# The sum of squares over each head of a layer kernel, computed from a rounded high part and a low part

## The chip, the cores and the metric

The kernel runs on one core of a Trainium2 chip. The metric is the device time of one execution in microseconds (us).

## What is computed

A first layer (attention over a dilated band in 16 heads, and a gated linear recurrence, HGRN2, in 8 heads in both directions) and two second layers (retention in 6 heads, differential attention in 4 heads, a recurrent unit on 768 channels) are applied to 512 positions of 2048 channels. All of it is float32. Every layer multiplies a normalized input with a wide weight matrix, mixes the heads, multiplies with an output matrix and adds a normalized residual. The change touches one step of the heads, the normalization of a head's output over its 128 channels:

```python
def rms_norm(x, g=None):
    x32 = x.astype(jnp.float32)
    y = x32 * lax.rsqrt(jnp.mean(x32 * x32, axis=-1, keepdims=True) + EPS)
...
o_hg = rmsnorm(o_fw + o_bw, g_hg).reshape(B, S, HG_W)                     # 8 HGRN2 heads
ret_out = rms_norm(ro).reshape(B, S, RET_W) * jax.nn.silu(rg)              # 6 heads, 2 layers
diff_out = (rms_norm(do, diff_subln_g[l]) * (1.0 - lam_init)) ...          # 4 heads, 2 layers
```

## The kernel before

Everything is held transposed: 128 channels on the partitions, 512 positions along them. A weight tile is 16 blocks of 128 x 128; the 242 tiles of the stream are numbered in the order in which TensorE (PE) takes them. The large products are made to float32 accuracy out of three products of rounded operands (fp32r): a weight is split into a rounded high part (ScalarE, `high`, L683) and a low part, weight minus high (GpSimd, shown as POOL, `low_parts`, L235), an activation likewise into `UH` and `UL`, and PE multiplies high with high, high with low and low with high (`quarter`, L287). Matrices of the heads' own work (scores, values, sums) are multiplied as plain float32.

The order of the work is written out by hand. `step` (one for each engine, L582 on PE, L867 on ScalarE, L1491 on VectorE, shown as DVE) takes four weight tiles in 16 places p = 0 to 15. On PE a place is one quarter of a tile, 12 products, and behind it the piece of head work that the head's schedule puts there (`hg_work` L396, `ret_work` L491, `dif_work` L562). On ScalarE a place is the split of the quarter that comes into the freed buffer, then head work; on VectorE a place is what has become due of the finished tile, then head work. So each engine works down a list of its own, in order, and semaphores tie them together: `w_free` (PE has finished a quarter), `z_free` (a PSUM bank is read), and one pair or more for each piece of head work. In VectorE's places 3 and 7 of the retention and differential-attention steps, `rotated` (L1263) comes ahead of the head work of the place: it waits for the last quarter of the tile, then multiplies the bank with the cosine row (L1269) and the parts of 64 or 32 partitions with the sine row (L1273, two or four instructions), and adds (L1277).

The sum over a head's channels runs over three engines, each at a place of its list:

- HGRN2 head (8 times): PE has made the head's output in the bank OB at place 13 (L436); ScalarE squares it into a row of `work` at its place 13 (L760); PE multiplies ones with that row at place 14, behind the quarter (`sum_rows`, L351, called at L439); ScalarE takes the inverse root at place 14 (L707, L709) and VectorE scales at place 15 (L1365, L1368). VectorE prepares the next head at its place 14 (`hg_prepare`, L1285, five instructions L1291 to L1297), then takes the tile of its place 15 out of the bank (`rstd_mul`, L1241).
- Retention head (12 times): PE output at place 6 (L506), ScalarE's square at place 6 (L819), PE's sum at place 8 (L510), VectorE scales at place 8 (L1453, L1455). VectorE's place 7 holds `rotated` and no head work. In 10 of the 12 the rotation is by halves of 64 partitions, in the other two (the sixth head of each layer) by 32.
- Differential head (8 times): PE output at place 4 of the following step (L546), ScalarE's square there (L834), PE's sum at place 5 (L560, from `GROUPED`), VectorE reads scores at place 4 (L1473) and scales at place 5 (L1460). The last head of each layer has no following step: its square is taken by ScalarE at L1194, its sum by PE at L671, its scaling by VectorE at L1840, between the low parts of the output product's operand (`low`, L1567, of `low_tile`, L1562).

A float32 product is shown in the trace as two PE instructions, so `sum_rows`' one call gives "x2".

Of the kernel before, what the change touches and what calls it, by code (L numbers as in the profile page):

```python
# [30 lines left out]
P = 128  # L31
# [82 lines left out]
def build(nc, wt, xT, pT, pos1, pos2, par1, par2, dlam, gw, cst, idn, masks, bias, dec, cmask, out):  # L114
    ctx = ExitStack()
    with ctx:
# [19 lines left out]
        W = sb("work", [P, ROWS, S])  # L136
        work_at = nc.sbuf_base - ROWS * S * 4
        XW = nc.alloc_sbuf_tensor_at("next_weights", [P, 16, S], F32R, offset=work_at + E_ROW * S * 4)
        XV = nc.alloc_sbuf_tensor_at("out_weights", [P, 8, S], F32R, offset=work_at + X_ROW * S * 4)
        MSK = sb("level_masks", [P, 8, P], U8)  # L140
        ONES = sb("ones", [P, P])
        IDN = sb("identity", [P, P])
        PR1 = sb("params_1", [P, PAR1])
        PR2 = sb("params_2", [P, LAYERS, PAR2])
# [141 lines left out]
        def _(pe):  # L286
# [64 lines left out]
            def sum_rows(src, bank, wait, done):  # L351

                pe.wait_ge(*wait)
                pe.matmul(bank[:], ONES[:], src, start=True, stop=True).then_inc(sem(done), 1)

            def sum_rows_last(n):

                pe.wait_ge(sem("sq_used"), PRIMED + n + 15)
                pe.matmul(OB[:], ONES[:], row(ACC), start=True, stop=False)
                pe.wait_ge(sem("sq_ready"), n + 16)  # L360
                pe.matmul(OB[:], ONES[:], row(SQ1), start=False, stop=True).then_inc(sem("sq_used"), 1)

# [33 lines left out]
            def hg_work(j, p):  # L396

                if p == 1:
                    turn_v(row(VT), (sem("z_free"), j * 4 + (T_HG + 4 - T_HGG)), "hv_turned")
                    pe.wait_ge(sem("x8_free"), PRIMED + j)  # L400
                    for n in range(3):
                        mm = small_level(j, n, SC[0], n)
                    mm.then_inc(sem("lv_done"), 1)
                if p == 5:
                    pe.wait_ge(sem("cmp_free"), PRIMED + j * 2)
                    for n in range(3, 6):
                        small_level(j, n, SC[1], n - 3)
                    pe.wait_ge(sem("dia_free"), PRIMED + j)
                    half_level(j, 6).then_inc(sem("lv_done"), 1)
                if p == 7:  # L410
                    half_level(j, 7).then_inc(sem("lv_done"), 1)
                if p == 9:
                    pe.wait_ge(sem("qk_ready"), j * 5 + 4)
                    pe.wait_ge(sem("cmp_free"), PRIMED + j * 2 + 1)
                    for c in range(4):
                        kk = row(KB if c % 2 else KF)[:, c * P:(c + 1) * P]
                        d = c ^ 1
                        qq = row(QF if d % 2 else QB)[:, d * P:(d + 1) * P]
                        mm = pe.matmul(SC[0][:, c * P:(c + 1) * P], kk, qq, start=True, stop=True)  # L419
                    mm.then_inc(sem("lv_done"), 1)  # L420
                if p == 11:
                    pe.wait_ge(sem("qk_ready"), j * 5 + 5)
                    pe.wait_ge(sem("hvn_ready"), j + 1)
                    pe.wait_ge(sem("hro_ready"), PRIMED + j)
                    for c in range(4):
                        bank = TP[c // 2]
                        kk = row(KF if c < 2 else KB)[:, c * P:(c + 1) * P]
                        qq = row(QF)[:, 256:512] if c < 2 else row(QB)[:, 0:256]
                        mm = pe.matmul(bank[:, (c % 2) * 256:(c % 2) * 256 + 256], kk, qq, start=True, stop=True)
                    mm.then_inc(sem("lv_done"), 1)  # L430
                if p == 13:
                    pe.wait_ge(sem("at_ready"), j + 1)
                    pe.wait_ge(sem("x9_free"), j + 1)
                    pe.wait_ge(sem("hg_done"), PRIMED + j)
                    for c in range(4):
                        mm = pe.matmul(OB[:], row(HVN)[:, c * P:(c + 1) * P], row(AT + c), start=(c == 0), stop=(c == 3))  # L436
                    mm.then_inc(sem("hav_done"), 1)
                if p == 14:
                    sum_rows(row(HSQ), TP[1], (sem("hsq_ready"), j + 1), "hss_done")  # L439

            def att_scores(j, a):

# [48 lines left out]
            def ret_work(j, p, b):  # L491
# [15 lines left out]
                                       start=(c == 0), stop=(c == 3), skip_group_check=True)  # L507
                    mm.then_inc(sem("rav_done"), 1)
                if p == 8:
                    sum_rows(row(NRO), TP[1], (sem("rsq_ready"), j + 1), "rss_done")  # L510
                if p == 9:

                    pe.wait_ge(sem("ra_ready"), PRIMED + j * 4 + 4)
# [43 lines left out]

            def dif_sums(j):

                sum_rows(row(NRO), TP[1], (sem("dsq_ready"), j + 1), "dss_done")  # L560

            def dif_work(j, p, late=None):  # L562

# [118 lines left out]
        def _(act):  # L682
# [28 lines left out]
            def sigmoid(r, done):  # L711
# [4 lines left out]
                act.drain()  # L716
                act.activation(row(r), row(r), ACT.Exp, scale=-1.0).then_inc(sem(done), 1)  # L717

            def gate_sigmoid(n):

                act.wait_ge(sem("g_bounded"), n + 1)
                sigmoid(TM, "gexp")
# [15 lines left out]
            def hg_work(j, p):  # L738
                if p <= 2:
                    hg_copies(j, p + 2)  # L740
                if p == 2:
                    hg_copies(j, 5)
                if p == 1:
                    act.wait_ge(sem("hav_done"), PRIMED + j)
                    act.wait_ge(sem("hv_turned"), j + 1)
                    copy(row(HVN), TP[0][:], "hvn_ready")
                if p == 7:
                    act.wait_ge(sem("lv_done"), j * 5 + 3)
                    copy(view(AT, 0, [[S + P, 4], [1, P]]), VB[:].rearrange("p (c t) -> p c t", c=4), "dia_free")
                if p == 9:  # L750
                    act.wait_ge(sem("lv_done"), j * 5 + 4)
                    copy(view(AT, P, [[2 * S + 2 * P, 2], [S - P, 2], [1, P]]),
                         SC[0][:].rearrange("p (a b t) -> p a b t", a=2, b=2), "x8_free")
                if p == 11:
                    act.wait_ge(sem("lv_done"), j * 5 + 5)
                    copy(view(AT, 256, [[S, 2], [1, 256]]), TP[0][:].rearrange("p (a t) -> p a t", a=2))
                    copy(view(AT + 2, 0, [[S, 2], [1, 256]]), TP[1][:].rearrange("p (a t) -> p a t", a=2), "x9_free")
                if p == 13:
                    act.wait_ge(sem("hav_done"), PRIMED + j + 1)
                    act.activation(row(HSQ), OB[:], ACT.Square).then_inc(sem("hsq_ready"), 1)  # L760
                if p == 14:
                    act.wait_ge(sem("hg_done"), PRIMED + j)
                    inv_root(TP[1], row(HRO), P, (sem("hss_done"), j + 1), "hro_ready")
# [26 lines left out]
            def ret_work(j, p, load=None, b=None, cl=None):  # L790
# [25 lines left out]
                if p == 6:  # L816
                    act.wait_ge(sem("ret_done"), PRIMED + j)
                    act.wait_ge(sem("rav_done"), PRIMED + j + 1)
                    act.activation(row(NRO), OB[:], ACT.Square).then_inc(sem("rsq_ready"), 1)  # L819
                if p == 8:  # L820
                    inv_root(TP[1], row(NRO), P, (sem("rss_done"), j + 1), "rro_ready")

# [7 lines left out]
            def dif_squares(j):  # L830

                act.wait_ge(sem("dif_done"), PRIMED + j)
                act.wait_ge(sem("dav_done"), PRIMED + j * 4 + 4)
                act.activation(row(NRO), OB[:], ACT.Square).then_inc(sem("dsq_ready"), 1)  # L834

            def dif_root(j):

# [392 lines left out]
        def _(v):  # L1230
# [48 lines left out]
            def take_heads(done):  # L1279
# [2 lines left out]
                v.tensor_copy(row(QT), row(QN))  # L1282
                v.tensor_copy(row(KTR), row(KN)).then_inc(sem(done), 1)

            def hg_prepare(j):  # L1285

                v.drain()
# [52 lines left out]
            def hg_work(j, p):  # L1340
# [14 lines left out]
                if p == 9:  # L1355
                    products(j, 8)
                    v.wait_ge(sem("dia_free"), PRIMED + j + 1)
                    for g in range(4):
                        a = W[32 * g:32 * g + 32]
                        dst = bass.AP(a.tensor, a.offset + AT * S + 32 * g, [a.ap[0], [S + P, 4], [1, 32]])  # L1360
                        i = v.tensor_copy(dst, row(AC)[32 * g:32 * g + 32, 0:P].rearrange("p (c t) -> p c t", c=4))
                    i.then_inc(sem("at_ready"), 1)
                if p == 15:
                    v.wait_ge(sem("hro_ready"), PRIMED + j + 1)
                    v.tensor_tensor(row(HTMP), OB[:], row(HRO), ALU.mult)  # L1365
# [76 lines left out]
            def ret_work(j, p, m=None):  # L1442
                lru_work(j, p, m)
                if 1 <= p <= 4:
                    c = p - 1
                    if c == 0:
                        v.wait_ge(sem("dec_loaded"), j * 16 + 16)
                    v.wait_ge(sem("rs_done"), j * 4 + c + 1)
                    v.tensor_tensor(view(0, RA[c], [[1, S - c * P]]), SC[c % 2][:, 0:S - c * P], row(DEC)[:, 0:S - c * P],
                                    ALU.mult).then_inc(sem("ra_ready"), 1)  # L1450
                if p == 8:
                    v.wait_ge(sem("rro_ready"), j + 1)
                    v.tensor_tensor(row(NRO), OB[:], row(NRO), ALU.mult)  # L1453
# [11 lines left out]
            def dif_work(j, p, m=None, late=None):  # L1465

                at = GROUPED
                if p in at["scores"]:
                    a = at["scores"][p]
                    w = (a + 1) * P  # L1470
# [330 lines left out]
            for l in range(LAYERS):  # L1801
# [34 lines left out]
                     late=l * DIF_HEADS + DIF_HEADS - 2)  # L1836
                lru_gate(Tile(T_L2 + R_LG + 4, (PER_LAYER, l)), gl + 14, 4)

                low(l * 32 + 64, MIX[:], b=8)
                dif_out(l * DIF_HEADS + DIF_HEADS - 1, 9)  # L1840
                low(l * 32 + 64, MIX[:], a=8, b=12)
# [133 lines left out]
```

## Time and profile before

| | |
|---|---|
| three runs, us | 3123.7, 3124.75, 3125.0 (median 3124.75) |
| span of the profiled execution, us | 3121.8 |
| own time of the profiled execution | not listed apart; the median run is 2.95 us above the span |
| TensorE weight load busy | 2410.3 us (77%) |
| VectorE busy | 1641.8 us (53%) |
| ScalarE busy | 1227.8 us (39%) |
| GpSimd busy | 1316.8 us (42%) |
| mean granted clock of TensorE | 0.992 of full |

The span is the time between the first and the last instruction of the profiled execution. Busy shares of engines that work side by side do not add up. A row of a timeline gives the start in us from the span's start, the time it took in us, the engine, the line of the kernel, the operation with what it writes and reads, its size, and how many instructions are merged in the row; brackets at the end give the engine's idle time just before and the instruction that ended it. A matmul's record reaches past the start of the next one, since matmuls are pipelined; so distances between starts are what counts on PE.

### The profile page before, as it was taken

What the parts mean: (1) busy time and instruction counts of PE and PEld (TensorE: products, weight loads), DVE (VectorE), ACT (ScalarE), POOL (GpSimd) and SP (SyncE); (2) the same over time, 40 slices, a digit from 0 to 9 for tenths busy, and PEclk for the clock granted to TensorE, in tenths of its full rate; (3) what the DMA queues carried; (4) which work ended last, traced back from release to release, by engine and by line L of the source; (5) the groups of instructions that cost most, each with busy time, mean ns of one, the idle gap of its engine ahead of it and who ended that gap; (6) DMA issues with size and microseconds to landing.
All of it is one profiled execution on the core that took longest, in us unless ns stands there. A gap on an engine that the chain in (4) does not pass through costs nothing.

```text
span 3121.8 us, 44761 instructions
## 1 busy us (share of the span) xinstructions
PE 3041.7 (97%) x15518; PEld 2410.3 (77%) x15518; DVE 1641.8 (53%) x2261; ACT 1227.8 (39%) x2164; POOL 1316.8 (42%) x1006
## 2 busy tenths in 40 slices
PE   8999999999999999999999999999999999999997
PEld 6877778777777787777777777788777777777886
DVE  5377666554554414657565664461275646645412
ACT  6445444333334333444233333453332333334532
POOL 4444344333334244452434344444534434443444
PEclk9999999999999999999999999999999999999998
DMA  6222212222222323233322222233342222222322
GB/s 240 103 84 98 81 69 82 79 73 76 74 74 81 122 94 135 95 109 121 128 71 97 76 81 84 79 114 129 108 160 90 85 88 81 85 81 81 145 98 94
DMA packets 60872, 307.70 MB, mean 99 GB/s; under 512 B 5712, under 2 KB 6096, under 8 KB 29520
## 3 DMA queue, kind: packets, MB, share of 16 engines
q1 hardware_dynamic: 38224, 259.54, 23.2%
q10 hardware_dynamic: 22528, 46.60, 4.3%
q8 instruction: 71, 1.16, 0.2%
q14 instruction: 49, 0.40, 0.0%
HBM read 287.77 MB, written 18.35 MB: 98 GB/s over the span
## 4 chain that ended last, share of the span: by engine, by line
PE 48%; issue 27%; POOL 14%; DVE 7%; DVEq 2%; ACT 1%; POOLq 0%; DMA 0%; ACTq 0%; SPq 0%
PE z L302 37%; POOL w_low L239 13%; DVE work L1428 2%; DVEq L1510 1%; DVE work L1417 1%; PE z L318 1%; PE turned L302 1%; PE scores L526 1%; PE scores L499 1%; PE o_bank L506 1%; DVE work L1579 1%; PE scores L302 1%; PE scores L536 1%; PE o_bank L546 1%; PE v_bank L335 1%
## 5 line engine op out<-in xcount | busy, mean ns | idle before, releaser
L239 POOL TENSOR_TENSOR w_low<-w_raw,w_high 128x512 fp32r<-128x512 f32 x932 | 1256.0, 1352 | 1785.0 <-ACT w_high L688 1778.3
L302 PE MATMUL z<-u_high,w_high 128*128 128x512 f32 x3408 | 1371.7, 402 | 2.9 <-POOL w_low L239 2.2
L302 PE MATMUL z<-u_high,w_low 128*128 128x512 f32 x3408 | 1329.0, 390 | 0.0
L302 PE MATMUL z<-u_low,w_high 128*128 128x512 f32 x3408 | 1327.7, 390 | 0.0
L688 ACT ACTIVATE w_high<-w_raw 128x512 fp32r<-128x512 f32 x928 | 578.5, 629 | 1275.1 <-PE z L302 1177.4
L302 PEld LDWEIGHTS z<-u_high,w_high 128*128 128x128 f32 x3408 | 640.1, 188 | 149.2 <-issue 16.9
L302 PEld LDWEIGHTS z<-u_low,w_high 128*128 128x128 f32 x3408 | 640.3, 188 | 143.7 <-issue 14.4
L302 PEld LDWEIGHTS z<-u_high,w_low 128*128 128x128 f32 x3408 | 639.6, 188 | 136.1
L1579 DVE TENSOR_TENSOR work<-work 128x512 f32<-128x512 f32 x87 | 99.7, 1146 | 363.8 <-ACT work L935 350.6
L1241 DVE TENSOR_TENSOR work<-z,work 128x512 f32<-128x512 f32 x110 | 76.1, 692 | 166.1 <-PE z L302 145.1
L1269 DVE SCALAR_TENSOR_TENSOR work<-z,work 128x512 f32<-128x512 f32 x56 | 38.7, 692 | 188.9 <-PE z L302 188.3
L1273 DVE SCALAR_TENSOR_TENSOR work<-z,work 32x512 f32<-32x512 f32 (+1 forms) x176 | 120.9, 687 | 2.4
L713 ACT ACTIVATE work<-work 128x512 f32<-128x512 f32 x72 | 45.5, 632 | 138.2 <-DVE work L1253 90.9
L318 PE MATMUL z<-u_high,next_weights 128*128 128x512 f32 x192 | 71.9, 416 | 20.8 <-DVE u_low L1564 13.2
L700 ACT ACTIVATE work<-turned 128x512 f32<-128x512 f32 (+2 forms) x100 | 53.4, 542 | 64.3 <-PE turned L471 42.5
L1313 DVE TENSOR_TENSOR work<-work 128x512 f32<-128x512 f32 x64 | 64.0, 1000 | 19.0 <-PE scores L419 7.2
L1260 DVE TENSOR_TENSOR mixed<-work 128x512 f32<-128x512 f32 (+1 forms) x35 | 24.3, 694 | 85.5 <-ACT work L717 85.5
L1277 DVE TENSOR_TENSOR work<-work 128x512 f32<-128x512 f32 x56 | 64.1, 1144 | 5.6 <-issue 0.6
L318 PEld LDWEIGHTS z<-u_high,next_weights 128*128 128x128 f32 x192 | 38.6, 201 | 34.6 <-issue 22.6
L1428 DVE SCALAR_TENSOR_TENSOR work<-work 128x512 f32<-128x512 f32 x72 | 61.2, 850 | 5.7 <-issue 0.4
L1390 DVE CUSTOM_DVE_ANT_0 work<-scores,work 128x512 f32<-128x512 f32 x64 | 41.7, 689 | 34.7 <-PE scores L447 26.1
L700 ACT ACTIVATE work<-work 128x512 f32<-128x512 f32 x80 | 48.8, 647 | 24.9 <-DVE work L1313 20.3
(265 smaller groups left out, 3106.9 us busy)
## 6 DMA issues: line engine op xcount, KB each, us to landing
w_raw<-in_wt SPq DMA_DIRECT2D x241, 1024.0 KB, 4.8
out_hT<-work ACTq DMA_DIRECT2D x8, 1024.0 KB, 7.6
work<-out_hT ACTq DMA_DIRECT2D x8, 1024.0 KB, 10.3
work<-in_xT SPq DMA_DIRECT2D x4, 1024.0 KB, 17.9
e_scratch<-work ACTq DMA_DIRECT2D x1, 4096.0 KB, 19.5
work<-in_xT ACTq DMA_DIRECT2D x4, 1024.0 KB, 10.5
work<-in_gw ACTq DMA_DIRECT2D x2, 1792.0 KB, 10.0
work<-in_dec ACTq DMA_DIRECT2D x12, 256.0 KB, 2.6
```

Source lines behind the costliest of these rows:

```text
L239: pool.tensor_tensor(WL[:, 4 * q:4 * q + 4, :], RAW[:, t.odd, 512 * q:512 * q + 512].rearrange("p (k c) -> p k c", k=4), WH[:, 4 * q:4 * q ...
L302: mm = pe.matmul(bank[:], w[:, k, :], u[:, k, :], start=(k == 0 and n == 0), stop=(k == KT - 1 and n == 2))
L318: mm = pe.matmul(bank[:], w[x], u[:, k, :], start=(k == 0 and n == 0), stop=(k == KT - 1 and n == 2))
L688: act.activation(WH[:, 4 * q:4 * q + 4, :], RAW[:, n.odd, 512 * q:512 * q + 512].rearrange("p (k c) -> p k c", k=4), ACT.Copy).then_inc(se ...
L700: i = act.activation(dst, src, ACT.Copy, **kw)
L713: act.activation(row(r), row(r), ACT.Exp, scale=-1.0)
L1241: v.tensor_tensor(dst, (Z[t.odd] if bank is None else bank)[:], row(RSTD), ALU.mult).then_inc(sem("z_free"), 1)
L1273: i = v.scalar_tensor_tensor(out=row(TM)[o:o + half], in0=z[x:x + half, :], scalar=-scale if first else scale, in1=row(sin)[o:o + half], o ...
L1277: v.tensor_tensor(row(dst), row(dst), row(TM), ALU.add)
L1313: i = v.tensor_tensor(x, x, y, ALU.mult)
L1428: v.scalar_tensor_tensor(out=R_, in0=R_, scalar=-1.0 / f, in1=TB, op0=ALU.add, op1=ALU.mult)
L1579: i = v.tensor_tensor(row(ACC), row(ACC), row(SQ0 + s), ALU.add)
```

## The change

In the three places a head's square is now taken twice by ScalarE, once in float32 into the row as before and once rounded (fp32r) into a new buffer SUM_HIGH; VectorE subtracts the rounded one from the row, in place; PE multiplies ones with the rounded part and then with the low part, both as fp32r products, into the same bank. PE now waits for VectorE's semaphore in place of ScalarE's. VectorE's subtraction stands at place 13 (HGRN2), behind `rotated` at place 7 (retention), first of all in place 5 (differential), and ahead of `low` for the last differential head.

```diff
+        WR = nc.alloc_sbuf_tensor_at("work_rounded", [P, ROWS, S], F32R, offset=work_at)
+        SUM_HIGH = sb("sum_high", [P, S], F32R)
...
+            def sum_parts(r, bank, wait, done):
+
+                pe.wait_ge(*wait)
+                pe.matmul(bank[:], ONES[:].bitcast(F32R), SUM_HIGH[:], start=True, stop=False)
+                pe.matmul(bank[:], ONES[:].bitcast(F32R), WR[:, r, :], start=False, stop=True).then_inc(sem(done), 1)
...
                 if p == 14:
-                    sum_rows(row(HSQ), TP[1], (sem("hsq_ready"), j + 1), "hss_done")
+                    sum_parts(HSQ, TP[1], (sem("hsq_low"), j + 1), "hss_done")
...
                 if p == 8:
-                    sum_rows(row(NRO), TP[1], (sem("rsq_ready"), j + 1), "rss_done")
+                    sum_parts(NRO, TP[1], (sem("rsq_low"), j + 1), "rss_done")
...
-                sum_rows(row(NRO), TP[1], (sem("dsq_ready"), j + 1), "dss_done")
+                sum_parts(NRO, TP[1], (sem("dsq_low"), j + 1), "dss_done")
...
+            def head_squares(r, done):
+
+                act.activation(row(r), OB[:], ACT.Square)
+                act.activation(SUM_HIGH[:], OB[:], ACT.Square).then_inc(sem(done), 1)
...
-                    act.activation(row(HSQ), OB[:], ACT.Square).then_inc(sem("hsq_ready"), 1)
+                    head_squares(HSQ, "hsq_ready")
...
-                    act.activation(row(NRO), OB[:], ACT.Square).then_inc(sem("rsq_ready"), 1)
+                    head_squares(NRO, "rsq_ready")
...
-                act.activation(row(NRO), OB[:], ACT.Square).then_inc(sem("dsq_ready"), 1)
+                head_squares(NRO, "dsq_ready")
...
+            def low_squares(r, wait, done):
+
+                v.wait_ge(*wait)
+                v.tensor_tensor(WR[:, r, :], row(r), SUM_HIGH[:].bitcast(F32), ALU.subtract).then_inc(sem(done), 1)
...
+                if p == 13:
+                    low_squares(HSQ, (sem("hsq_ready"), j + 1), "hsq_low")
                 if p == 15:
                     v.wait_ge(sem("hro_ready"), PRIMED + j + 1)
...
+                if p == 7:
+                    low_squares(NRO, (sem("rsq_ready"), j + 1), "rsq_low")
                 if p == 8:
                     v.wait_ge(sem("rro_ready"), j + 1)
...
                 at = GROUPED
+                if late is not None and p == at["sums"]:
+                    low_squares(NRO, (sem("dsq_ready"), late + 1), "dsq_low")
                 if p in at["scores"]:
...
+                low_squares(NRO, (sem("dsq_ready"), l * DIF_HEADS + DIF_HEADS), "dsq_low")
                 low(l * 32 + 64, MIX[:], b=8)
```

## Rows read from the trace of the kernel before

**Rows 1.** The page, busy time of each engine, its share and instructions.
```profile
PE 3041.7 (97%) x15518; PEld 2410.3 (77%) x15518; DVE 1641.8 (53%) x2261; ACT 1227.8 (39%) x2164; POOL 1316.8 (42%) x1006
```
**Rows 2.** Waits of PE: who for whom, us in total, times, longest.
```profile
PE scores L381 <- ACT work L700: 3.5, 3, 1.4
```
**Rows 3.** Timeline of PE, first HGRN2 head, around the sum.
```profile
222.48 0.39 PE L302 MATMUL z<-u_high,w_low 128*128 128x512 f32 x1
222.71 1.02 PE L354 MATMUL turned<-work,ones 128*128 128x512 f32 x2
...
223.80 0.40 PE L302 MATMUL z<-u_low,w_high 128*128 128x512 f32 x1
```
**Rows 4.** Timeline where PE's fp32r products wait for a subtraction of VectorE.
```profile
1050.85 0.69 DVE L1562 TENSOR_TENSOR u_low<-mixed,u_high 128x512 fp32r<-128x512 f32 x1 [0.70 <-ACT u_high L700]
...
1051.60 0.50 PE L335 MATMUL z<-u_high,out_weights 128*128 128x512 f32 x1 [0.58 <-DVE u_low L1562]
...
1052.40 0.40 PE L335 MATMUL z<-u_high,w_high 128*128 128x512 f32 x1
```
**Rows 5.** Timeline, a retention head rotated by 64: VectorE, then PE.
```profile
1604.09 0.69 DVE L1269 SCALAR_TENSOR_TENSOR work<-z,work 128x512 f32<-128x512 f32 x1 [10.06 <-PE z L302]
...
1606.27 0.69 DVE L1277 TENSOR_TENSOR work<-work 128x512 f32<-128x512 f32 x1
...
1606.61 1.02 PE L354 MATMUL turned<-work,ones 128*128 128x512 f32 x2
...
1607.70 0.40 PE L302 MATMUL z<-u_low,w_high 128*128 128x512 f32 x1
```
**Rows 6.** Timeline, the retention head rotated by 32.
```profile
1821.59 1.02 PE L354 MATMUL turned<-work,ones 128*128 128x512 f32 x2
...
1822.55 1.30 POOL L239 TENSOR_TENSOR w_low<-w_raw,w_high 128x512 fp32r<-128x512 f32 x1 [1.42 <-ACT w_high L688]
...
1822.65 1.75 DVE L1277 TENSOR_TENSOR work<-work 128x512 f32<-128x512 f32 x1
1824.52 0.69 DVE L1453 TENSOR_TENSOR work<-o_bank,work 128x512 f32<-128x512 f32 x1
```
**Rows 7.** Timeline, third HGRN2 head: VectorE, ScalarE's square, PE's sum.
```profile
328.69 1.28 DVE L1291 TENSOR_SCALAR work<-work 128x512 f32<-128x512 f32 x1 [0.17 <-issue]
...
333.57 0.60 ACT L760 ACTIVATE work<-o_bank 128x512 f32<-128x512 f32 x1 [2.80 <-PE o_bank L436]
...
336.11 1.02 PE L354 MATMUL turned<-work,ones 128*128 128x512 f32 x2
...
339.93 0.69 DVE L1241 TENSOR_TENSOR work<-z,work 128x512 f32<-128x512 f32 x1 [6.23 <-PE z L302]
```
**Rows 8.** Timeline, first differential head: VectorE's last score read, PE's sum.
```profile
1914.53 0.09 DVE L1473 DVE_READ_ACCUMULATOR2_ANT small<- 128x1 f32 x1
...
1915.39 1.02 PE L354 MATMUL turned<-work,ones 128*128 128x512 f32 x2
```
**Rows 9.** Timeline, third differential head: PE, VectorE, GpSimd.
```profile
2019.53 1.02 PE L354 MATMUL turned<-work,ones 128*128 128x512 f32 x2
...
2020.32 0.08 DVE L1473 DVE_READ_ACCUMULATOR2_ANT small<- 128x1 f32 x1
...
2020.50 1.30 POOL L239 TENSOR_TENSOR w_low<-w_raw,w_high 128x512 fp32r<-128x512 f32 x1 [1.67 <-ACT w_high L688]
```
**Rows 10.** Timeline, last differential head of a layer: square, GpSimd, sum.
```profile
2071.16 0.58 ACT L834 ACTIVATE work<-o_bank 128x512 f32<-128x512 f32 x1
...
2071.33 1.51 POOL L239 TENSOR_TENSOR w_low<-w_raw,w_high 128x512 fp32r<-128x512 f32 x1 [0.19 <-ACT w_high L688]
...
2072.31 1.02 PE L354 MATMUL turned<-work,ones 128*128 128x512 f32 x2
```
**Rows 11.** One stretch: us, busy (x) of PE, PEld, DVE, ACT, POOL, PEclk, DMA share, GB/s.
```profile
1410.00:1416.00 6.00, 5.93 (x15) 4.72 (x16) 5.78 (x8) 1.61 (x3) 0.00 (x0) 0.54 0.00 0
```
**Rows 12.** Timeline of PE at the start of that stretch.
```profile
1410.07 0.76 PE L318 MATMUL z<-u_high,next_weights 128*128 128x512 f32 x1 [5.11 <-DVE u_low L1564]
```

## The prediction

> **What bounds the kernel now.** I read the busy shares first: PE is busy 97% of the span, the others 39 to 53% [rows 1]. So a microsecond taken out of PE's list is a microsecond won, as long as nobody else becomes late, and a microsecond for which PE has to stand is one lost. The table of PE's waits comes second: what it shows in the heads' work is small, and one entry bears on this change, the small levels of an HGRN2 head, which wait for a copy of ScalarE in three of the eight heads already [rows 2]. Last comes the timeline around each of the 28 sums (8 HGRN2, 12 retention, 8 differential), since the change makes a chain of three engines out of one of two there, and what counts is who has arrived when PE reaches the sum. The pattern repeats to 0.1 us within each kind, so one site of each kind is shown.
>
> **The product itself.** In the first head a product starts at 222.48, the sum at 222.71, and the second product behind the sum at 223.80 [rows 3]. Undisturbed products are 0.23 apart (222.48 to 222.71). From 222.48 to 223.80 is 1.32; two pitches of 0.23 would be there without the sum; so the float32 sum costs 0.86. Two fp32r products cost two pitches, 0.46. Gain 0.40 a sum, 28 x 0.40 = 11.2 us if PE never waits. For two more records of PE and nothing else this would be the whole story.
>
> **The price of a wait.** Where PE's fp32r products wait for a subtraction of VectorE, that one ran from 1050.85 for 0.69, to 1051.54; the first product started at 1051.60 and the fourth at 1052.40 [rows 4]. The same subtraction, same shapes, is added here, so its duration is 0.69. Let the end of the low part be E. PE's two sum products and one of the main stream come first, and the fourth, which is the second of the main stream, starts at E + 0.86. Against this I set the old start of the same product, 1.09 after the sum's (222.71 to 223.80) [rows 3].
>
> **Retention, rotation by 64 (10 sites).** VectorE's place 7 begins with the rotation of the tile that PE finished 2.5 us before the sum; VectorE has idled 10.06 us for it and starts at 1604.09 [rows 5]. It ends with the addition at 1606.27 + 0.69 = 1606.96. The low part stands behind it in the list, though both squares are out long before. Between the addition and the next instruction of the following piece of work lie 0.12 (1822.65 + 1.75 to 1824.52) [rows 6]. So the low part runs 1607.08 to 1607.77, and the second product behind the sum starts at 1607.77 + 0.86 = 1608.63 in place of 1607.70 [rows 5]: +0.93 each, the 0.40 already in it. PE stands from about 1606.5 on. Ten sites: +9.3.
>
> **Retention, rotation by 32 (2 sites).** Four sine instructions in place of two put the addition at 1822.65, and there it takes 1.75 in place of 0.69, since GpSimd began its own subtraction at 1822.55 and held on for 1.30 [rows 6]. It ends at 1824.40, the low part runs 1824.52 to 1825.21, and the product starts at 1826.07. The old one is at 1821.59 + 1.09 = 1822.68. +3.39 each, two sites +6.8. GpSimd's subtraction there is of a quarter ahead of the sum, so PE's standing does not move it.
>
> **Differential, first two heads of each layer (4 sites).** VectorE's last score read ends at 1914.62 [rows 8]; low part 1914.74 to 1915.43 with the same gap; product at 1916.29 against 1915.39 + 1.09 = 1916.48. -0.19 each, in all -0.8.
>
> **Differential, third head (2 sites).** Here VectorE is busy with a gate and reads the scores until 2020.40, when PE would have begun the sum already, at 2019.53. GpSimd begins at 2020.50 [rows 9], within 0.02 of where the gap of 0.12 puts the low part. If VectorE is first, the product starts at 2020.52 + 0.69 + 0.86 = 2022.07 against 2020.62, +1.45; if GpSimd is first, at 2020.50 + 1.30 + 0.69 + 0.86 = 2023.35, +2.73. Neither row decides; I take the middle, +2.1, and keep both ends. Two sites: +4.2. The rule that makes the two ends is one of the Trainium skill, SBUF — State Buffer, in what it says of the shared port pair: VectorE with two SBUF inputs and GpSimd exclude each other for a whole instruction. The 1.75 agrees with it.
>
> **Differential, last head (2 sites).** Both squares end by 2071.16 + 2 x 0.60 = 2072.36, the 0.60 being the square's duration [rows 7, 10]; GpSimd holds on until 2071.33 + 1.51 = 2072.84. Low part 2072.84 to 2073.53, product at 2074.39 against 2072.31 + 1.09 = 2073.40: +1.0 each, +2.0. The lows of the output operand start 1 us later; PE needs them only when the rest of the last quarters is through, so I count nothing for it.
>
> **HGRN2 (8 sites).** The square starts at 333.57, the sum at 336.11 [rows 7]. Two squares at 0.60 in a row and 0.69 for the low part give 335.5, and PE loads its ones one pitch ahead of the sum, at 335.88. In time, 0.4 to spare. The 0.40 is won here, but the place has a queue behind it: VectorE used to prepare the next head from 328.69 until 333.70 (339.93 less 6.23 idle) [rows 7], ahead of the square; now it stands at place 13 first. From 335.6, five instructions in 5.0 (or 3.4 without what GpSimd blocked) end between 339.0 and 340.6. PE's tile, which VectorE takes next, is ready at 339.93 - 0.40 = 339.53. So VectorE is between 0.5 early and 1.1 late; the middle is 0.3 late, and this is the chain that ends in the copy for which PE waits in three heads already [rows 2]. I let the five heads of the loop keep 0.1 each, the first two (angles of the rotation tables are behind the low part too) nothing, the last one, with no head to prepare, 0.4. In all -0.9; ends -3.2 and +2.
>
> ScalarE's extra square (28 x 0.60) and its queue, the splits of weights, cost nothing: it idles 2.80 before the square in rows 7. VectorE's 28 x 0.69 is counted only where it makes PE late. SyncE's queue and the DMAs are not touched. The inverse root and the scaling behind each sum shift with PE.
>
> **Sum:** 9.3 + 6.8 - 0.8 + 4.2 + 2.0 - 0.9 = +20.6 on a span of 3121.8, so 3142.4; with the 2.95 between span and median run, 3145.3 us, +0.66%. The change saves PE 11.2 us of work and makes it stand for about 32.
>
> **Rivals.**
> (a) *The low parts are in time and PE gains.* Then the time is 3124.75 - 11.2 = 3113.5. The mechanism is VectorE's place 7: the squares are out before VectorE's idle time ends at 1604.09, so a low part taken in that idle time would cost nothing. It decides at the point where the low part ends by 1606.4; the list puts it behind the rotation, 1.4 later. For it speaks the idle 10.06 [rows 5], against it the order of the list, which an in-order engine cannot change. 4%.
> (b) *Late, but by less, within noise.* If the waits that PE has behind these heads took most of it back, or the wake-up were free, about 3129. Against: those waits hang on gates that PE itself starts after the sum, so they move along. 5%.
> (c) *The clock falls.* At the two retention heads by 32 PE stands 3.7 us at a stretch (1821.6, where the sum was, to 1825.3). After a wait of 5.11 [rows 12] the granted clock was 0.54 in the next 6 us, near the lower level of 1.2 GHz [rows 11], which cost 0.46 x 6 = 2.8 us. Twice that: 3145.3 + 5.5 = 3150.8. For it: the kind of wait; against: it is shorter, and PE had been busy without a break ahead of it. The Trainium skill (TensorE: Matmul & The Clock Gate, Part 1) says of the gate, too, that an idle array is throttled to the lower clock; the two rows agree. 10%.
> (d) *HGRN2 becomes bound by VectorE.* If its preparation ends at the late end, 0.7 is lost in each of seven heads rather than kept: 3150. 6%, and part of the range.
> (e) *The sum is no cheaper in fp32r than I read.* Then PE loses 11.2 more, 3156. Against it stand the same shapes at a pitch of 0.23. 1%.
> My forecast, with its own small spread, has 74%.
>
> **The numbers.** A measurement of this kernel can tell about 0.2% (6 us) from no change. The likeliest case is the sum, 3145.3. Low end: the third heads unblocked (-1.3), HGRN2 keeping its whole gain (-2.3), gaps of 0.12 that are not there (-2): 3139.7, rounded to 3139. High end: third heads blocked (+1.3) and either the clock or HGRN2: 3152. Faster by over 0.2%: 0.04. Within: 0.05. Slower: 0.91.
>
> **What would show it.** Right: in PE's waits a new entry, sum for VectorE's low part, 20 times (12 retention, 4 of the differential beyond 0.4 us, 4 hardly), about 1.5 us each at the rotation by 64 and 3.7 at that by 32, none in the HGRN2 heads; low parts of 0.69; starts behind the retention sums 0.93 later; the entry of rows 2 longer than 3.5. Wrong: no waits at place 8 of retention, a low part ahead of L1277, a sum product longer than two pitches, or a PEclk below 1.00 around 1830.

## The result and the profile after

The change made the kernel slower: 3152.8 us (median of four runs, 3151.7 to 3156.3) against 3124.25 us (3123.7 to 3125.0); the ratio is 1.0094, with a 95% interval of 1.0081 to 1.0107. The forecast was 3145.3, with a range that ended at 3152. The direction was right, and so were the waits at the retention and differential sums; 7.5 us of the growth were not in the sum.

The page of the changed kernel, its first rows:

```profile
span 3149.9 us, 44817 instructions
...
PE 3041.9 (97%) x15518; PEld 2414.0 (77%) x15518; DVE 1655.2 (53%) x2289; ACT 1239.1 (39%) x2192; POOL 1314.4 (42%) x1006
```

Beside [rows 1] PE's busy time is the same and VectorE and ScalarE have 28 instructions more each. The span has grown by 28.1 us, about as much as PE's idle time. That PE's busy time is equal hides two things: 28 cheaper sums take some 11 us off it, and something else puts as much on, of which the clock (below) is a part. The waits of PE tell who made it stand (who for whom, us in total, times, longest):

```profile
PE turned L361 <- DVE work_rounded L1301: 23.6, 16, 3.4
...
PE scores L389 <- ACT work L708: 6.1, 7, 2.0
PE turned L374 <- DVE work L1296: 4.2, 10, 1.6
```

L361 is the first rounded product of a sum, L1301 the subtraction; this entry is new. L389 is L381 of before: 3.5 us in 3 places have become 6.1 in 7 [rows 2].

**A retention head, rotation by 64** (timeline; answers to [rows 5]):

```profile
1610.96 0.69 DVE L1290 TENSOR_TENSOR work<-work 128x512 f32<-128x512 f32 x1
...
1611.73 0.69 DVE L1301 TENSOR_TENSOR work_rounded<-work,sum_high 128x512 fp32r<-128x512 f32 x1
...
1612.48 0.50 PE L361 MATMUL turned<-sum_high,ones 128*128 128x512 f32 x1 [1.02 <-DVE work_rounded L1301]
...
1613.28 0.40 PE L304 MATMUL z<-u_low,w_high 128*128 128x512 f32 x1
```

The rotation's addition (L1290) ends at 1611.65, the low part at 1612.42, and PE starts 0.06 later. The second product of the main stream is at 1613.28; the last one ahead of the sum was at 1611.07, so the two are 2.21 apart, against 1.32 before [rows 3, 5]: +0.89, where +0.93 was forecast.

**Laid side by side.** All figures are us. The starts of PE's last product ahead of each sum and of its second one behind it, in both traces, split the growth of the span. "At the sums" is what happens between these two products; "between" is all else.

| part | forecast | measured |
|---|---|---|
| retention sums, ten by 64 and two by 32 | +16.1 | +16.0 (0.88 to 1.24; 3.45 and 3.30) |
| differential sums: four first, two third, two last | -0.8, +4.2, +2.0 | -0.9, +4.6, +1.7 |
| HGRN2: at the eight sums | -3.2 | -3.3 |
| HGRN2: between them | +2.3 | +5.4 |
| between, all other parts of the kernel | 0 | +4.6 |
| all | +20.6 | +28.1 |

**The third differential head** of the two layers shows both orders of VectorE and GpSimd that stood in the forecast. First layer, then second:

```profile
2033.91 1.26 POOL L241 TENSOR_TENSOR w_low<-w_raw,w_high 128x512 fp32r<-128x512 f32 x1 [1.40 <-ACT w_high L696]
...
2034.17 1.54 DVE L1301 TENSOR_TENSOR work_rounded<-work,sum_high 128x512 fp32r<-128x512 f32 x1
...
2035.77 0.80 PE L361 MATMUL turned<-sum_high,ones 128*128 128x512 f32 x1 [2.67 <-DVE work_rounded L1301]
...
2896.85 1.84 POOL L241 TENSOR_TENSOR w_low<-w_raw,w_high 128x512 fp32r<-128x512 f32 x1 [1.68 <-ACT w_high L696]
2896.86 0.69 DVE L1301 TENSOR_TENSOR work_rounded<-work,sum_high 128x512 fp32r<-128x512 f32 x1
...
2897.60 0.50 PE L361 MATMUL turned<-sum_high,ones 128*128 128x512 f32 x1 [1.55 <-DVE work_rounded L1301]
```

In the first layer GpSimd had begun 0.26 earlier, and the subtraction took 1.54. In the second both began at the same time; VectorE's took its 0.69 and GpSimd's was drawn out to 1.84. One waits for the other, as the Trainium skill says of the port pair that the two share (SBUF — State Buffer, two separate sides). PE waited 2.67 and 1.55. The second product came 3.18 and 1.42 later than before, where the forecast had 2.73 and 1.45. The first is beyond its end because the clock was low by then (PE's product took 0.80 and not 0.50); in e2, below, the same wait of 2.67 without that gave +2.54.

**The clock** is what the sum lacked. Stretches behind the first HGRN2 head (us; busy and count of PE, PEld, DVE, ACT, POOL; then PEclk, the granted clock as a share of the full 2.4 GHz; DMA share; GB/s):

```profile
228.00:234.00 6.00, 5.02 (x86) 4.03 (x84) 5.38 (x6) 3.64 (x7) 2.65 (x2) 1.00 0.36 125
234.00:238.00 4.00, 2.95 (x40) 2.47 (x41) 3.56 (x7) 2.93 (x6) 1.31 (x1) 0.82 0.36 150
238.00:242.00 4.00, 4.00 (x15) 3.14 (x15) 2.44 (x5) 1.68 (x3) 1.18 (x1) 0.76 0.00 0
```

A wait of 2.03 us at the small levels of the next head (L389) ends at 235.05. Behind it the granted clock is at its lower level, 1.2 GHz, for a while, and 0.18 x 4 + 0.24 x 4 = 1.7 us of full clock are missing. In the kernel before, PEclk is 1.00 here. The same 1.7 is missing at 294 to 298, 1834 to 1838 and 2034 to 2040, so four falls are new, 6.8 us. (The records of the clock put three of them 0.6 to 1.5 us behind the end of the wait, and the one at 2035 0.4 ahead of it.) Summed over the whole span, 29.9 us of full clock are missing after and 23.7 before; the last low stretch of the kernel happens to be 0.6 shorter.

In time a fall costs somewhat less than what is missing. The two retention heads by 32 had the same wait of 3.43; with the work up to the next head's sum, the one in the first layer, where the clock fell, cost 1.6 more than the one in the second, where it did not (a longer wait at L374 taken off). The first HGRN2 head, with waits of 2.02 to 2.03 in both, cost 2.09 behind the sum here and 0.67 in e2, where its clock stayed up: 1.4. So the four falls are about 6 of the 7.5 us.

### The profile page after: what moved, and what is told of

Read it like the earlier page. It is cut to its first block, busy times and chain, and to the rows that moved or that the text cites. A ratio compares the mean times of both kernels' runs of the same rounds, so it can differ in the third digit from the quotient of the medians.

```text
span 3149.9 us, 44817 instructions
## 1 busy us (share of the span) xinstructions
PE 3041.9 (97%) x15518; PEld 2414.0 (77%) x15518; DVE 1655.2 (53%) x2289; ACT 1239.1 (39%) x2192; POOL 1314.4 (42%) x1006
## 4 chain that ended last, share of the span: by engine, by line
issue 60%; POOL 32%; PE 6%; POOLq 1%; DMA 1%; ACT 1%; DVE 0%; DVEq 0%; ACTq 0%; SPq 0%
POOL w_low L241 31%; PE z L304 5%; DMA w_raw<-in_wt 1%; POOLq L240 1%; POOL next_weights L249 0%; PE scores L304 0%; PE v_bank L337 0%; PE z L337 0%; ACT u_high L708 0%; DVE mixed L1617 0%; POOLq L275 0%; POOLq L263 0%; POOLq L116 0%; ACT w_high L696 0%; DVEq L1886 0%
## 5 line engine op out<-in xcount | busy, mean ns | idle before, releaser
L1290 DVE TENSOR_TENSOR work<-work 128x512 f32<-128x512 f32 x56 | 64.4, 1150 | 5.5 <-issue 0.4
```

The source lines that it names most:

```text
L1290: v.tensor_tensor(row(dst), row(dst), row(TM), ALU.add)
```

## The experiments

Each group of kernels (e1 to e4, e5 to e8, e9 and e10) ran on one chip beside the kernel before, whose medians were 3123.35, 3123.59 and 3123.58 us in the three groups. So a kernel is compared with another group's, the change's among them, by what each adds to its own kernel before; the change adds 28.5. A site is one of the 28 sums; "stands at -0.41" means that the second product behind it comes 0.41 us sooner after the last one ahead of it than in the kernel before.

**e1: no low part.**

```diff
-                pe.matmul(bank[:], ONES[:].bitcast(F32R), WR[:, r, :], start=False, stop=True).then_inc(sem(done), 1)
+                pe.matmul(bank[:], ONES[:].bitcast(F32R), SUM_HIGH[:], start=False, stop=True).then_inc(sem(done), 1)
...
-                if p == 7:
-                    low_squares(NRO, (sem("rsq_ready"), j + 1), "rsq_low")
```

The other three calls of low_squares are gone in the same way, and PE waits for ScalarE's semaphores (hsq_ready, rsq_ready, dsq_ready).

> This kernel leaves the low part out: both rounded products read the rounded squares, PE waits for ScalarE's second square, and VectorE subtracts nothing. If the loss is the lateness of the low part (my theory), the 28 sums keep their 0.41 us each and nothing stands: 3124.3 - 28 x 0.41 = 3112.8 us, no wait at the sums, and the waits at the small levels of HGRN2 back at some 3.5 us. If instead ScalarE's second square (0.5 us, 28 times, ahead of weight splits) or the rounded products themselves cost the time, it stays above 3124. If HGRN2 cannot use an earlier sum whatever VectorE does, 3.3 us of the gain are missing: 3116.

Measured: 3114.3 us, 0.9968 of before (0.9956 to 0.9980). No wait at the sums is left in the table; 26 of the 28 sites stand at -0.41 to -0.42, those of the last differential head of the two layers at -0.35 and -0.19. So neither the rounded products nor the second square makes the loss at the sums. But behind the first two HGRN2 heads nothing had changed: waits of 2.02 and 1.90, and the clock down behind both, though VectorE had no low part to do:

```profile
235.08 0.46 PE L389 MATMUL scores<-work 128*32 128x32 f32 x32 [2.02 <-ACT work L708]
...
293.93 0.46 PE L389 MATMUL scores<-work 128*32 128x32 f32 x32 [1.90 <-ACT work L708]
...
568.17 0.46 PE L389 MATMUL scores<-work 128*32 128x32 f32 x32 [0.74 <-ACT work L708]
```

In the loop's heads the four waits of 0.22 to 0.24 that the changed kernel has were gone, and the one at 568 was back at 0.74.

**e2: the retention low part ahead of the rotation.**

```diff
-                if p == 7:
-                    low_squares(NRO, (sem("rsq_ready"), j + 1), "rsq_low")
...
                 for p in range(16):
                     s, q = divmod(p, 4)
+                    if work == "ret" and p == 7:
+                        low_squares(NRO, (sem("rsq_ready"), j + 1), "rsq_low")
                     if rot is not None:
```

> The change with VectorE's low part of the retention heads ahead of the rotation in place 7. Theory of order: ten sites go from +0.89 to -0.41 and two from +3.4 to -0.41, 13.0 + 7.6 = 20.6 us less, and the fallen clock behind the first of the long waits (1.7) is gone with it: 3152.8 - 20.6 - 1.7 = 3130.5, between 3129 and 3132.5. Rival, that the subtraction is late because VectorE is simply short of time in these heads: the rotation and all behind it are 0.8 later and PE waits elsewhere, mostly where it turns v behind the step, so less than half of it comes back: above 3142.

Measured: 3127.8 us, 1.0013 of before (1.0004 to 1.0022): +4.4, which is 24.1 less than the change and somewhat below the expected 3129 to 3132.5; the runs spread from 3125.8 to 3132.1, and the traced one is among the slowest. All twelve retention sites stand at -0.41 to -0.42. The timeline of the second head, VectorE's then PE's, shows why:

```profile
1604.15 0.69 DVE L1301 TENSOR_TENSOR work_rounded<-work,sum_high 128x512 fp32r<-128x512 f32 x1 [8.49 <-ACT sum_high L730]
1605.72 0.69 DVE L1282 SCALAR_TENSOR_TENSOR work<-z,work 128x512 f32<-128x512 f32 x1 [0.88 <-PE z L304]
...
1608.24 0.39 PE L361 MATMUL turned<-sum_high,ones 128*128 128x512 f32 x1
1608.46 0.39 PE L362 MATMUL turned<-work_rounded,ones 128*128 128x512 f32 x1
```

The low part lies in VectorE's idle time, which is left with 0.88 us behind it. The same twelve instructions at another place of the list move the kernel by 24 of the 28.5 us that the change cost. It was not a shortage of VectorE. In this trace the clock stayed up behind the first HGRN2 head (wait 2.02) and fell behind the second (1.91) and behind the third differential heads (2.67 in both layers).

**e3: HGRN2 heads as before.**

```diff
-                    sum_parts(HSQ, TP[1], (sem("hsq_low"), j + 1), "hss_done")
+                    sum_rows(row(HSQ), TP[1], (sem("hsq_ready"), j + 1), "hss_done")
...
-                    head_squares(HSQ, "hsq_ready")
+                    act.activation(row(HSQ), OB[:], ACT.Square).then_inc(sem("hsq_ready"), 1)
...
-                if p == 13:
-                    low_squares(HSQ, (sem("hsq_ready"), j + 1), "hsq_low")
```

> The change with the 8 HGRN2 heads as before (one square, float32 sum, no low part). I read a net +2.1 us out of the two traces for these heads: 8 x -0.41 at the sums, +2.6 of longer waits at the small levels, and two falls of the clock of 1.7 each that come right behind the two longest of these waits. Theory: 3152.8 - 2.1 = 3150.7, and PEclk 1.00 between 230 and 300 us. If the falls of the clock are the chip's own and not the waits', they stay and the kernel is no faster or even 1.3 slower (3152.8 + 3.3 - 2.6): 3153 to 3154.

Measured: 3147.4 us, 1.0075 of before (1.0062 to 1.0089). That adds 24.1, so it is 4.4 less than the change and not 2.1; the intervals of the two ratios overlap, so the medians do not show this excess by themselves. The two spans differ by 4.3. In the trace of e3 the HGRN2 part is as in the kernel before to 0.2 us and PEclk is 1.00 from 230 to 300, as the theory had it. The rest did not come from these heads themselves: the first retention head's wait at L374 (PE turns a row that VectorE has copied), 1.56 in the changed kernel, is 0.30 again, and the third differential sites stand at +1.41 and +1.64. Nor did the clock gain in all: with the two falls at the HGRN2 heads gone, it fell for 3.4 and 1.7 us of full clock behind the two waits of 3.44 and for 1.7 at 1024, and 29.8 us are missing over the span, as in the changed kernel. Where GpSimd's and VectorE's subtractions fall against each other differs from one kernel to the next.

**e4: early low parts, HGRN2 heads as before.** e2 and e3 together, and for the differential heads

```diff
-                if late is not None and p == at["sums"]:
+                if late is not None and p == at["last"]:
                     low_squares(NRO, (sem("dsq_ready"), late + 1), "dsq_low")
```

> HGRN2 heads as before, retention low parts ahead of the rotation, differential low parts at place 4 ahead of the scores in place of place 5; the last head of each layer as in the change. Theory of order: 12 retention and 4 differential sums at -0.41 (-6.6), two third heads at about +0.4, two last heads at +0.85: 3124.3 - 6.6 + 0.8 + 1.7 = 3120.2 us, faster than before. Rival, that PE's saved time is given back where other engines are due: 3124 to 3127.

Measured: 3119.1 us, 0.9985 of before (0.9976 to 0.9994). The four first differential sites stand at -0.41, the third ones at +0.44, the last ones at +0.83. The time is below the 3124 to 3127 of the rival.

**e5: only the HGRN2 heads** (retention and differential heads as before).

> Only the 8 HGRN2 heads changed; retention and differential heads as before. Theory: 8 x -0.41 at the sums, some +2.6 of longer waits at the small levels, and up to two falls of the clock at 1.7 each behind the two longest waits: 3123.4 - 3.3 + 2.6 + (0 to 3.4) = 3122.7 to 3126.1. If these heads cost on their own what their removal gave (5.3 us), 3128.7.

Measured: 3124.7 us, 1.0002 of before (0.9993 to 1.0011), the runs from 3122.6 to 3126.6. No change clear of noise, and no 5 us. Waits of 2.03 and 1.91 behind the first two heads, and the clock down behind both.

**e6: as e5, the next head prepared ahead of the low part.**

```diff
                     s, q = divmod(p, 4)
...
+                    early = hg is not None and work == "hg" and not between
+                    if early and p == 13:
+                        hg_prepare(j)
                     if work is not None:
...
-                    if hg is not None and p == 14:
+                    if hg is not None and p == 14 and not early:
                         hg_prepare(j if work == "hg" else None)
```

> As the kernel with only the HGRN2 heads changed, but in the five heads of the loop VectorE prepares the next head at place 13 ahead of the low part, in place of at 14 behind it. If the delayed preparation is what lengthens the waits at the small levels of the following heads (0.24 us in each, none before), these waits vanish there and the loop keeps its 0.41 a head: some 1.1 us less than its sibling; the two long waits behind the first two heads stay at 2.0. If the second square is the cause, nothing changes.

Measured: 3123.8 us, 1.0000 (0.9991 to 1.0009). The 0.9 between the siblings is within their intervals, so the medians do not decide; the waits do. The whole entry of PE for the small levels, for e5 and then for e6:

```profile
PE scores L389 <- ACT work L708: 6.1, 7, 2.0
```

```profile
PE scores L389 <- ACT work L708: 4.7, 3, 2.1
```

Seven waits have become three; the four of the loop are gone, and the one of 1.22 is 0.73. The delayed preparation was their cause. The two long waits are 2.06 and 1.90; this time the clock fell behind the first alone, and from the second sum to the third the growth is 0.41 where e5, with a fall, has 1.98.

**e7: as e5, one square, rounded, and no low part.** Both the float32 square and the subtraction are left out, and the rounded square is multiplied twice, so PE waits for ScalarE. Of the edit, against e5:

```diff
-                act.activation(row(r), OB[:], ACT.Square)
                 act.activation(SUM_HIGH[:], OB[:], ACT.Square).then_inc(sem(done), 1)
```

> Only the HGRN2 heads, with the low part and the float32 square both left out: one rounded square, and both rounded products read it. If the two long waits (2.0 us, 1.3 and 1.4 before) are those of a PE that comes 0.41 earlier to a chain of ScalarE (table loads, sines, root, copies), they are now 1.7 to 1.8 and the fallen clock behind them may or may not come. If the second square delays that chain, they are back at 1.3. The loop's heads keep 0.41 each: 3123.4 - 3.3 + 0.8 = 3120.9 without falls of the clock, 3124.3 with two.

Measured: 3122.2 us, 0.9996 (0.9987 to 1.0005). The waits are 1.77 and 1.89, the clock stayed up behind the first and fell behind the second (0.57 in 292 to 296). So without the second square PE still waits some 0.45 longer than in the kernel before (1.30 and 1.44): it comes 0.41 earlier to a chain of ScalarE that begins with the split of a weight quarter ahead of the sum, and goes on over two table loads, two sines, the root, VectorE's scaling and the copies. The gain of the sum is given back right there: behind the first head, whose clock stayed up, the work up to the next sum took 0.41 longer. The first of the two waits (not the second) is another 0.26 longer with two squares: ScalarE's L717 starts 1.03 after L715 rather than 0.76, with 0.34 idle for which the trace names nothing but "issue". What that is stays open.

**e8: parts only where they come in time.** e2's place for retention, e4's for the first two differential heads, e6's order for HGRN2 heads 3 to 7, head 8 as in the change. Float32 sums as before for the two first HGRN2 heads and the third and last differential heads. The edit on PE:

```diff
-            with pe.Fori(1, HG_HEADS) as i:
+            for i in (1, 2):
+                step(Tile(T_HG + 4 * i), work="hg", j=i - 1, parts=False)
+            with pe.Fori(3, HG_HEADS) as i:
                 step(Tile(T_HG, (4, i)), work="hg", j=i - 1)
```

> The parts only where they come in time: HGRN2 heads 3 to 8 (preparation first in the loop), all 12 retention heads with the low part ahead of the rotation, the first two differential heads of each layer with it ahead of the scores; 22 sums. The other six (two first HGRN2, third and last differential) are float32 as before. Theory: 3123.4 - 22 x 0.41 = 3114.4 us, no wait at any sum. Rival: PE's time comes back as waits elsewhere, 3117 or more.

Measured: 3114.45 us (3113.1 to 3114.9), 0.9971 of before (0.9959 to 0.9982), within 0.05 of the sum. There is no entry for a low part among PE's waits, and the small levels are back where they were:

```profile
PE scores L389 <- ACT work L716: 3.5, 3, 1.4
```

This version beats both kernels.

**e9: only the retention heads, as the change has them.**

> Only the 12 retention heads changed, as the change has them (low part behind the rotation); all others as before. Theory: ten sites at +0.89 and two at about +3.4 make +15.7; falls of the clock behind the two long waits add 0, 1.7 or 3.4: 3139.2 to 3142.6. If their lateness were paid only together with the other heads', less than +10.

Measured: 3142.35 us, 1.0056 (1.0042 to 1.0070): +18.8, within the expected range. The ten sites are at 0.88 to 0.90. Behind both long waits (3.43) the clock fell, for twice as long as elsewhere. Around the first of them:

```profile
1826.00:1830.00 4.00, 0.57 (x2) 0.41 (x2) 3.36 (x4) 0.63 (x1) 1.26 (x1) 0.83 0.76 262
1830.00:1834.00 4.00, 4.00 (x10) 3.06 (x10) 1.39 (x2) 1.32 (x2) 0.00 (x0) 0.50 0.00 0
1834.00:1838.00 4.00, 4.00 (x11) 2.40 (x10) 0.00 (x0) 1.10 (x2) 1.27 (x1) 0.82 0.00 0
```

**e10: the same with the subtraction twice.**

```diff
+                v.tensor_tensor(row(KN + 1), row(r), SUM_HIGH[:].bitcast(F32), ALU.subtract)
                 v.tensor_tensor(WR[:, r, :], row(r), SUM_HIGH[:].bitcast(F32), ALU.subtract).then_inc(sem(done), 1)
```

> The kernel with only the retention heads changed, with VectorE's subtraction done twice (once into a row that is free there, so the result is the same). If PE waits for VectorE one to one there, each of the 12 sites costs one more subtraction of 0.61 to 0.69: +7.3 to +8.3 over its sibling, and as the waits grow from 1.0 to 1.7 us, still no fall of the clock behind the ten short ones. If waits of this length do bring the clock down, up to 17 us more.

Measured: 3175.4 us, 1.0164 (1.0151 to 1.0178): +33.1 over its sibling, four times what I expected without a fall of the clock. The timeline of the second head, in order of VectorE, GpSimd, VectorE, PE:

```profile
1613.28 0.69 DVE L1301 TENSOR_TENSOR work<-work,sum_high 128x512 f32<-128x512 f32 x1
1613.81 1.28 POOL L241 TENSOR_TENSOR w_low<-w_raw,w_high 128x512 fp32r<-128x512 f32 x1 [1.43 <-ACT w_high L696]
1613.89 1.75 DVE L1302 TENSOR_TENSOR work_rounded<-work,sum_high 128x512 fp32r<-128x512 f32 x1
1615.69 0.79 PE L361 MATMUL turned<-sum_high,ones 128*128 128x512 f32 x1 [2.69 <-DVE work_rounded L1302]
```

The second subtraction's row reaches 0.55 beyond the end of GpSimd's: it takes 1.75 and not 0.69, and the wait is 2.69 and not 1.7: 10 x 1.67 + 2 x 0.60 = 17.9 of the growth. And at eleven of the twelve sites the clock now falls, where e9 has two falls. In e10 the full clock missing there adds to 22.2 us, in e9 to 6.8: 15.4 more, and 17.9 + 15.4 = 33.3, where the medians differ by 33.1 and the two traced spans by 34.1. I had expected no fall behind waits of 1.7; no wait had that length.

## Why the prediction was wrong, and where it was right

*The product itself* held: two rounded products in place of a float32 sum give 0.41 us back (0.40 forecast), shown without any wait by e1. *The price of a wait* held: E + 0.86 gave 0.93 and the sites show 0.88 to 0.90.

*Retention* held in mechanism and size at the sums, 16.0 against 16.1, and e2 showed the cause: the place in the list. *Differential* held as well, 5.4 against 5.4 in all (0.6 of the measured being the low clock in one third head), with the two orders in the third head one in each layer; that one came out each way was luck for the middle that I took. PE's table has 16 waits for low parts, 12 of retention and 4 of differential heads.

*The clock* is the step that failed. The sum put the cost of a lower clock at nothing, and only rival (c) had it, at two sites, because PE stands 3.7 us there, and for the range's high end as "either the clock or HGRN2". The runs show falls behind waits of about 1.9 to 2.7 us also, with 1.7 us of full clock missing each time, and 3.4 behind some of the longer ones. The changed kernel had four falls that the kernel before has not, only one of them at a site of the rival; 29.9 - 23.7 = 6.2 us of full clock, and about 6 us of time. It was no alternative to the sum but an addition to it. One sign that I had named for being wrong, a PEclk below 1.00 around 1830, did come, at 1834 to 1838.

The 2.8 us that rival (c) took for one fall was not a reading of one wait either. In the kernel before the clock was low long before the wait of 5.11 that ended at 1410.07 [rows 12], and PE had stood for 7.08 us ahead of that:

```profile
1400.00:1405.00 5.00, 2.08 (x2) 0.50 (x2) 2.04 (x2) 1.36 (x3) 3.29 (x3) 0.50 0.55 213
```

*HGRN2* is where half of these falls are. I forecast -0.9 for the eight heads and they cost +2.1. The five heads of the loop kept 0.17 each, not 0.1, although VectorE's delayed preparation made waits of 0.24 there (e6 took them away), and the last one kept 0.4. The first two, which I set at nothing, cost 1.7 and 1.6. The ground that I gave, that VectorE's angles would eat their gain, was wrong: it was ScalarE that was due there (e1, e7), and the waits grew from 1.3 and 1.4 to 2.0 and 1.9. The size was near for the wait alone, by luck: where the clock stayed up, such a head cost 0.25 (e2, first) or nothing (e6, second). The rest of their cost is the clock, which fell behind both. I had [rows 2] before me and read the three waits as a place where gain is lost; that a wait already there, made longer, has a second price, I did not count. My bounds for these heads did not fit each other either: 0.7 lost in each of seven heads is +4.9, with the last one's gain +4.5, which goes with the 3150 of rival (d) and not with the end of +2.

*A wait at L374*, longer in two retention steps (1.56 and 1.49 where 0.30 and 0.68 were), is the second thing that the forecast lacks, about 2 us; small differences both ways elsewhere take some 0.5 back. Ahead of the first of them VectorE's L1441 took 1.52 where the same instruction took 0.48 before, with GpSimd's subtraction begun 0.16 ahead of it. That e3 gave some 4.4 back while e5 cost 1.1 alone suggests that these last amounts do not add up head by head, though the intervals leave room for noise; which of them belongs to which head was not settled.

Whether the clock falls behind a given wait is not fixed either. Behind 3.43 us it did so in e9 in both layers, in the changed kernel in the first layer and not in the second. It may also be what widens the runs, which is not shown: 4.6 us from lowest to highest in the changed kernel, 1.1 in the eleven of e4, whose waits at the sums are below 1 us, but also up to 3.8 in the kernel before.

## What to carry to other kernels

Before an instruction is put into the list of an in-order engine, ask what stands ahead of it in that place and when that is released; idle time of the engine counts only if it lies ahead of the instruction, not behind it. Where a saved time arrives at a place that already waits for another engine, the saving is lost there, and where the wait grows towards 2 us PE's clock may fall on top: price both, and add them to the sum rather than keep them for the end of the range. A change of this kind should be made site by site where the new operand is in time, which here turned +0.94% into -0.29%.

## What the runs showed of the hardware that was not expected

- The granted clock fell behind single waits of PE of 1.9 to 2.7 us in a kernel that is otherwise 97% busy, at a cost of 1.7 us of full clock a time (3.4 at one of the nine falls behind the 2.69 us of e10); behind waits of 1.0 to 1.4 us (ten sites each, in the changed kernel and in e9) it never did. Of a gap that the kernel before has, 2.01 us at 1023.69, the clock there fell in e1, e3, e6, e7, e8 and e10, and not in the others. At this length the fall is not the same from kernel to kernel; each kernel was traced in one execution, so whether it differs between executions of one kernel is not shown. The Trainium skill (TensorE: Matmul & The Clock Gate, Part 1) has idle time bring the array to the lower level; these rows agree.
- An unnamed 0.26 us between two instructions of ScalarE (L715 and L717), there behind the first HGRN2 head in the five kernels with two squares in it (the change, e1, e2, e5 and e6) and in none of the others, e7 with its one square among them. Its cause is open.
